# Attention loop of a two-layer decoder: projection evictions queued one step later, ScalarE's half first

## The diff under test

The evictions of the projections q, k and u in the loop are entered in the list, due one step later, behind the next exp; for q and k the half on ScalarE comes first and VectorE's second (before: VectorE's first). Whoever takes the bank first lets such an eviction be issued. The sums of the key blocks are cast into `ksb` behind the last k eviction instead of in front of the gate's matmul. The distance from the pooling mix to its matmul goes from 2 to 4 steps, from the choice of blocks to its transpose from 2 to 3, and from the attention output to its transpose from 3 to 2. The release of u's weight tile is moved in the code, not in order.

```diff
+QE = ("act", "dve")
@@
             def long_bank():
                 fctr[0] += 1
-                return 6 + fctr[0] % 2
+                b = 6 + fctr[0] % 2
+                run_due("ev%d" % b)
+                return b

             def short_bank():
-                return 6 + (fctr[0] + 1) % 2
+                b = 6 + (fctr[0] + 1) % 2
+                run_due("ev%d" % b)
+                return b
+
+            def settle():
+                for tag in ("ev6", "ev7", "bs"):
+                    run_due(tag)
@@ def run_due
                 for it in list(todo):
+                    if not any(it is z for z in todo):
+                        continue
@@ def u_done
-                if c == 3:
-                    rel(l, "u", g)
@@
-                    later(2, "um", True, um)
+                    later(4, "um", True, um)
@@
+            def block_sums(st):
+                for h in range(2):
+                    S.op("dve", lambda e: e.tensor_copy(ksb[0:64, st, h, :], ksum[h * 64:(h + 1) * 64, st, :]),
+                         reads=[R_ksum[st]], writes=[R_ksb[st]])
+
+            block_sums(0)
+
             def gate_a(m, c):
                 st, i = m % 2, c % 2
+                settle()
                 run_due("gd")
                 b = short_bank()
-                if c == 2:
-                    for h in range(2):
-                        S.op("dve", lambda e: e.tensor_copy(ksb[0:64, st, h, :], ksum[h * 64:(h + 1) * 64, st, :]),
-                             reads=[R_ksum[st]], writes=[R_ksb[st]])
@@
-                    later(2, "gB%d" % c, True, lambda: gate_b(m, c))
+                    later(3, "gB%d" % c, True, lambda: gate_b(m, c))
@@ def part(k), the last piece of a projection
                     if kind == "u":
-                        u_done(m, c, b, now[0] >= 120)
+                        if c == 3:
+                            rel(l, "u", m)
+                        late_u = now[0] >= 120
+                        later(1, "ev%d" % b, False, lambda: u_done(m, c, b, late_u))
                         return
                     if c == 3:
                         rel(l, kind, m)
                     if kind == "q":
-                        evac_q(c, b, ("dve", "act"))
+                        later(1, "ev%d" % b, False, lambda: evac_q(c, b, QE))
                     else:
-                        evac_k(c, b, m % 2, ("dve", "act"))
+                        later(1, "ev%d" % b, False, lambda: evac_k(c, b, m % 2, QE))
+                        if c == 3:
+                            later(2, "bs", False, lambda: block_sums(m % 2))
@@ def values
-                        later(3, "tr", True, tr)
+                        later(2, "tr", True, tr)
@@ the loop over steps
+                if s % 40 == 39:
+                    settle()
                 if s + 1 < len(steps):
                     scores(s + 1)
                 attend(s)
```

## The computation

```python
for layer in range(2):
    h = rms_norm(x, g)                                  # x: (8, 2048, 1024)
    q, k, v, u, gates = split(h @ w_in)                 # 8 heads of 64
    # attention: each query takes its own block of 256 keys (causal) and the
    # 3 fully past blocks with the largest q . mean(k_block)
    y_a = moba_attention(q, k, v) @ w_branch_a
    # pooling: trailing means over 2, 4, 8, 16 positions minus the token,
    # then a 128 x 128 map for each of the 4 groups
    y_b = multiscale_pool(u, w_pool, pool_scale) @ w_branch_b
    x = x + (sigmoid(g0) * y_a + sigmoid(g1) * y_b) @ w_out
    x = x + conv_gated_mlp(rms_norm(x, g2), w_up, conv_w, conv_b, w_down)
return rms_norm(x, g3)
```

## The kernel as it stood

| what | before |
|---|---|
| time, median of 3 runs | 2075.25 us |
| the profiled execution's own time | 2076.59 us |
| its span, slowest core | 2075.5 us |
| spans of the 8 cores | 2067.5 to 2075.5 us |
| mean granted TensorE clock of the cores | 0.981 to 0.984 |
| TensorE busy | 1879.0 us (91%) |
| VectorE busy | 1260.3 us (61%) |
| ScalarE busy | 826.2 us (40%) |
| TensorE busy from 100 to 200 us / 200 to 300 us (attention of layer 1) | 79.62 / 78.10 us |
| TensorE busy from 400 to 500 us (behind the attention) | 99.53 us |

### Profiler output for the unedited kernel

One profiled execution on the slowest core, in us unless ns is written; L12 is line 12 of the kernel. 1 busy time (PEld: TensorE's weight loads), 2 busy tenths in 40 slices (PEclk: granted clock), 3 DMA queues, 4 the chain that ended last, 5 costly groups with the idle time before them and its releaser, 6 DMA issues.

```text
span 2075.5 us, 32261 instructions; the slowest of 8 cores (2067.5 to 2075.5 us)
## 1 busy us (share of the span) xinstructions
PE 1879.0 (91%) x12086; PEld 948.3 (46%) x12288; DVE 1260.3 (61%) x1720; ACT 826.2 (40%) x995; POOL 124.9 (6%) x240
## 2 busy tenths in 40 slices
PE   1878877999999999999988887799999999999997
PEld 1645544444444444444455554444444444444443
DVE  2744555333578748768774554633346884894887
ACT  3466556222334314224436555532223440440442
POOL 1000000000010000000010000000000000000000
PEclk9999999999999999999999999999999999999998
DMA  9100110222132222222140010013222232222214
GB/s 227 19 13 4 27 16 12 31 42 36 16 57 36 41 41 33 39 42 32 20 59 12 7 27 8 14 21 46 31 31 42 41 41 36 35 38 41 39 19 163
DMA packets 38664, 79.62 MB, mean 38 GB/s; under 512 B 4320, under 2 KB 8544, under 8 KB 38496
## 3 DMA queue, kind: packets, MB, share of 16 engines
q0 software_dynamic: 33760, 60.39, 19.9%
q1 hardware_dynamic: 4752, 17.15, 2.5%
HBM read 129.51 MB, written 8.39 MB: 66 GB/s over the span
## 4 chain that ended last, share of the span: by engine, by line
PE 81%; DVE 6%; issue 5%; ACT 4%; DMA 2%; SPq 1%; DVEq 0%; POOL 0%; ACTq 0%; POOLq 0%
PE ps L463 41%; PE ps L976 14%; PE ps L468 5%; PE ps L919 5%; PE ps L757 4%; ACT Pt L774 3%; PE ps L791 3%; PE ps L863 3%; PE ps L860 3%; PE ps L502 2%; DMA xs<-xt 2%; DVE hs L458 1%; SPq L152 1%; PE ps L448 1%; PE ps L432 1%
## 5 line engine op out<-in xcount | busy, mean ns | idle before, releaser
L463 PE MATMUL ps<-hs,ring 128*128 128x512 bf16 x3880 | 873.0, 382 | 16.7 <-DVE hs L458 9.4
L463 PEld LDWEIGHTS ps<-hs,ring 128*128 128x128 bf16 x3968 | 389.6, 98 | 485.4 <-issue 26.2
L774 ACT ACTIVATE Pt<-ps 128x1024 bf16<-128x1024 f32 x320 | 277.4, 894 | 82.2 <-PE ps L757 51.4
L976 PE MATMUL ps<-hid,ring 128*128 128x512 bf16 x1378 | 304.9, 379 | 1.6
L955 DVE SCALAR_TENSOR_TENSOR tg<-ps,pv,tg 128x1024 f32<-128x1024 f32 (+2 forms) x176 | 225.7, 1282 | 75.9 <-ACT tg L951 66.7
L951 ACT ACTIVATE tg<-ps,pv 128x1024 f32<-128x1024 f32 x88 | 106.1, 1205 | 333.7 <-PE ps L463 333.7
L955 DVE SCALAR_TENSOR_TENSOR tv<-ps,pv,tv 128x1024 f32<-128x1024 f32 (+2 forms) x176 | 225.2, 1280 | 13.2 <-ACT tv L951 4.0
L976 PEld LDWEIGHTS ps<-hid,ring 128*128 128x128 bf16 x1408 | 137.1, 98 | 163.6 <-issue 0.6
L468 PE MATMUL ps<-hs,ring 128*128 128x512 bf16 x580 | 172.4, 392 | 20.7 <-DVE ub L592 7.9
L757 PE MATMUL ps<-qz,kz 72*128 72x512 bf16 (+3 forms) x640 | 184.0, 358 | 0.0
L951 ACT ACTIVATE tv<-ps,pv 128x1024 f32<-128x1024 f32 x88 | 106.0, 1204 | 194.9 <-PE ps L463 194.9
(11 more groups left out here) (81 smaller groups left out, 1414.3 us busy)
## 6 DMA issues: line engine op xcount, KB each, us to landing
ring<-w_up POOLq DMA_DIRECT2D x88, 256.0 KB, 3.9
ring<-w_in POOLq DMA_DIRECT2D x64, 256.0 KB, 4.7
xs<-xt SPq DMA_DIRECT2D x16, 512.0 KB, 27.5
yt<-yst SPq DMA_DIRECT2D x16, 512.0 KB, 2.6
ring<-w_down POOLq DMA_DIRECT2D x32, 224.0 KB, 3.6
ring<-w_ab POOLq DMA_DIRECT2D x16, 256.0 KB, 4.9
ring<-w_out POOLq DMA_DIRECT2D x16, 256.0 KB, 4.6
ring<-w_down POOLq DMA_DIRECT2D x16, 256.0 KB, 3.9
```

The source lines that it names most:

```text
L463: S.op("pe", lambda e: [e.matmul(bank(b), w[:, kc, :], hs[:, c, kc, :], start=(kc == 0), stop=(kc == 7)) for kc in range(8)][-1], reads=[r ...
L774: S.op("act", lambda e: e.activation(Pt[:, pi, 0:n], ps[:, sl * 1024:sl * 1024 + n], AF.Exp, scale=0.125), reads=[PB[2 * sl], PB[2 * sl + ...
L976: S.op("pe", lambda e: [e.matmul(bank(b), w[:, kc, :], hid[:, kc, c * 512:(c + 1) * 512], start=(kc == 0), stop=(kc == nk - 1)) for kc in ...
```

## Timing with the edit

Run time went down by 3.0%.

The changed kernel takes 2012.36 us (median of 4 runs, 2011.6 to 2012.94) against 2075.32 us for the kernel before in the same session: a ratio of 0.9695, 95% interval 0.9678 to 0.9711. That is 63 us less, where 17 us less had been forecast, and it lies outside the range. In some executions two or all four cores of one die show a lower granted clock and a span 27 us or more longer than the other cores'; executions with four such cores are left out of all comparisons, and averages over cores leave such cores out.

What follows compares the result with a forecast made beforehand. The prediction took TensorE, working in order, to be held by short waits, the largest for exps, rather than by its own throughput all the time. Its sum was 2075 - 18 (exps) - 8 (block sums) + 9 (banks) = 2058 us, range 2043 to 2072.

Steps and rivals of the forecast that it cites:

- the first term: TensorE's wait for exps before the value matmuls in the attention loop: 26 us hang on q and k evictions, 18 us saved.
- I take 18 us as saved: Exp waits: 30 of 48 q and k evictions stall TensorE at 0.87 us, 26 us; 18 saved, as 0.59 us must still fit.
- The block sums: TensorE's wait in front of the first gate matmul: sums prepared well ahead give back 8 of 10 us.
- I add 9 us: Transpose, pooling or gate matmuls wait for banks that later evictions leave later: ten more waits at 0.9 us.
- The way to the other side: Next step's short matmuls meet evictions in half of 48 cases, 1.5 us each: 36 us, ending at 2085 us; slower: chance 0.10.

## Afterwards

### Why the prediction was wrong

The main cause of the 63 us: in the kernel before, the exps of the attention loop stood in ScalarE's in-order queue behind its half of a q or k eviction, which itself waited for VectorE's half. TensorE waited 56.6 us for exps, 41.7 us of it in 36 waits behind such evictions. After the change none of these 36 is left and the wait for exps is 12.4 us, 44.2 us less.

The prediction's direction and mechanism held; the sizes did not, and most of all that of the first term.

- **"I take 18 us as saved" from exp waits was the step that failed.** It took 30 of 48 evictions as stalling, at the mean wait of 0.87 us, and let 8 of those 26 us stand, since ScalarE's 0.59 us still had to fit between exps. Measured: 36 waits behind q and k evictions, of 1.16 us each, and all of them gone, 44.2 us less wait for exps in all. The mean over all 65 waits mixed these with 29 shorter ones behind the evictions of u and of the pooling matmul (15.0 us, 0.52 us each). And the 0.59 us do fit: in the timeline after, ScalarE's half follows its exp with no gap, while TensorE is at work on values, scores and projection pieces. That the time falls on ScalarE was no reason to keep a third of the stall.
- **Two parts of the edit cure it together, and the order of the halves does more.** The kernel before with only the halves swapped took 2049.6 us, 26 us less, and its exp waits were 24 us: those behind q and k evictions fell from 41.7 to 9.0 us. The deferral removes these 9.0. The changed kernel with only VectorE's half first again took 2042 us at best, 30 us more than with ScalarE's first, and its exp waits were 40 us, single ones up to 4.4 us. There the trace shows VectorE's half queued behind VectorE's pooling and gate chains. The prediction saw the wait for VectorE's half but priced it at the length of one instruction.
- **The block sums** were put at 8 us given back. TensorE's wait for them fell by 8.4 us, and putting the cast back at the gate cost 7 us. This was right, though by the balance more of the 7 us came by way of the clock than of waits.
- **"I add 9 us" for short matmuls that meet a later eviction in their bank** was real in a reduced kernel, but not in this one. With q and k deferred alone (u at once, block sums at the gate, old distances) the loop's waits other than those for exps and block sums rose by 13 us, 14.2 us being the pooling matmul behind q evictions, and the kernel took 2053 us. In the kernel as changed they rose by 2 us: waits for a q eviction were 7.1 us in 6 before, on transposes, and 7.1 us in 6 after, on pieces of v and the gate. The old distances alone cost 5 us there, u at once alone 4 us (both differences with overlapping intervals), the block sums at the gate 7 us: together 16 us, while undoing all three cost 41 us, by the balance half of it waits and half clock. The remaining 25 us come from the way they act together; which pair it is was not run and stays open.
- **Two terms were missing.** The time lost to a lower granted clock fell from 34.7 to 25.8 us a core, 8.9 us, an estimate from above, and 6.0 us more went that is in neither the waits nor the clock, with 54 fewer waits in the loop (133 to 79). Together they match the fall of TensorE's own busy time, 15.2 us for the same matmuls; what the part beside the clock is stays open.
- **The way to the other side**, 24 collisions of 1.5 us with the deferred evictions and 2085 us, came true in kind but not in number: the changed kernel has 6, four of 1.45 us and two of 0.65 us, and the kernel with q and k deferred alone had 6 of 2.4 us on the pooling matmul.

The sum by measured terms, mean over the cores (which fell by 2.6 us more than the median time of the slowest core): 44.1 us for exps, 8.4 for block sums, less 1.8 for other waits, 8.9 for the clock, 6.0 rest, together 65.6 us of span.

### What to carry to other kernels

When a late instruction on the critical path stands behind another one in an in-order queue, list every wait by what stood in front of it, and price each kind by its own mean. The stall behind a cross-engine wait can be as long as the other engine's backlog and not only as the one instruction waited for: here up to 4.4 us for an instruction of 0.68 us. It paid to let the engine that feeds the critical path take its half of a shared eviction first and behind its urgent work, and to let the engine with slack do the waiting. Then look at who wants the bank that is held longer. The swap of the halves alone gave 26 of the 63 us; swap and deferral of q and k together gave no more, 23 us. The companions (the deferral of u, the earlier block sums, the new distances), each worth 4 to 7 us when taken back singly from the full change, were worth 41 us together.

### What the runs showed of the hardware

The granted clock turned out to be a term of the balance. Windows of 10 us of the kernel before (core 6; busy us and instructions of PE, PEld, DVE, ACT, POOL, then the granted clock):

```profile
210.00:220.00 10.00, 6.96 (x83) 4.18 (x82) 7.16 (x16) 6.05 (x9) 1.58 (x3) 0.97 0.33 39
220.00:230.00 10.00, 8.79 (x100) 5.87 (x99) 6.87 (x16) 5.73 (x8) 0.53 (x1) 0.86 0.41 70
...
310.00:320.00 10.00, 5.06 (x34) 2.32 (x35) 7.39 (x17) 3.15 (x6) 0.00 (x0) 0.66 0.01 2
```

and of the kernel after (core 1), the same passage from one pair of heads to the next as the first two:

```profile
200.00:210.00 10.00, 7.56 (x100) 5.35 (x98) 8.70 (x19) 5.29 (x7) 0.54 (x1) 1.00 0.66 104
210.00:220.00 10.00, 9.50 (x157) 7.96 (x157) 5.84 (x13) 5.75 (x8) 0.00 (x0) 1.00 0.01 2
```

In the kernel before TensorE was busy for 6.96 of 10 us, with waits of up to 1.4 us, and then the clock fell to its lower level, 1.2 GHz, for the end of this stretch and the start of the next, so that the mean is 0.97 and 0.86; after the change it stays at 2.4 GHz there. What the lower level costs is seen on two score matmuls of the same size in the timeline of before, at 258.28 and at 302.57 us:

```profile
258.28 0.60 PE L757 MATMUL ps<-qz,kz 72*128 72x512 bf16 x2
...
302.57 1.04 PE L757 MATMUL ps<-qz,kz 72*128 72x512 bf16 x2
```

The Trainium skill, in "TensorE: Matmul & The Clock Gate", section "A second HAM failure mode: psum-queue depth-cycling", describes a kernel in which frequent short idles of TensorE between matmul groups let its clock go back and forth between the two levels. The traces here agree: the loop's waits are at most 4.4 us each, most of them under 1.5 us, the clock goes to its lower level 15 times on core 6 of the kernel before and 10 times on core 1 of the kernel after, and the time lost to it ranges from 25 to 46 us over the eight kernels. It does not follow the sum of the waits alone: the kernel with the halves swapped has 81.7 us of waits and 36.8 us lost, the one with q and k deferred 79.3 and 46.3 us. What else sets it is not shown; no run here isolates it.
